# Eight modulation chunks ahead of the projections, and expert weights in paired loads of 2 MB

## The edit

- Eight chunks of w_ada, in four loads of 2 MB into four buffers of their own, come ahead of the first projection, where there were eleven loads of 1 MB through four buffers. The first two chunks of w_in are loaded behind the last of them, where two were still to follow. The tokens come after the first pair.
- The three chunks taken out move: two beside the phase gc of layer 0, one (number 15) to the transposes of queries and keys.
- The experts' weights come in loads of 2 MB, a pair of the six buffers each; a load waits until both chunks of its pair are split.
- In rounds 1 to 6 of an expert the second down chunk is split ahead of the inner product.

```diff
 ADA = NMOD * D // CC
-ADA_FIRST = ADA - 13
-ADA_SLOTS = 4
+ADA_FIRST = 8
+ADA_TURNS = 15
+X_AFTER = 3
...
-                        if j >= ADA_SLOTS:
-                            sp.wait_ge(ada_done, j - ADA_SLOTS + 1)
-                        ada_load(0, j, ada_first[:, j % ADA_SLOTS, :], ada_first_loaded[j % ADA_SLOTS])
-                        if j == ADA_FIRST - 3:
+                        if j % 2 == 0:
+                            sp.dma_start(ada_first[:, j // 2], A["w_ada"][0].rearrange("(t p) c -> p t c", p=P)[:, :, ds(j * CC, 2 * CC)]).then_inc(
+                                ada_first_loaded[j // 2], 16)
+                        if j == ADA_FIRST - 1:
                             load(name, l, 0, wait=False)
-                        if j == ADA_SLOTS - 1:
+                        if j == 1:
                             sp.dma_start(x[:, :, 0:SEQ], A["x_t"].rearrange("(k p) t -> p k t", p=P)).then_inc(x_loaded, 16)
...
+                if (name, l) == ("ag_b", 0):
+                    sp.wait_ge(ada_done, ADA_TURNS)
+                    ada_load(0, ADA_TURNS, ada_raw[:], ada_loaded)
...
             def moe_load(e, q, j, slot_, w, row, rows, col, cols):
-                sp.wait_ge(lo_done, q * MOE_N + (j + (DENSE_CHUNKS - MOE_RAW + 1)))
-                sp.dma_start(moe_slot(slot_).rearrange("p (t c) -> p t c", t=rows),
+                sp.wait_ge(lo_done, q * MOE_N + (j + 1 + (DENSE_CHUNKS - MOE_RAW + 1)))
+                sp.dma_start(moe_pair(slot_).rearrange("p s c -> p (s c)").rearrange("p (t c) -> p t c", t=rows),
...
-                for a in range(4):
-                    moe_load(e, q, j + a, (slot0 + a) % MOE_RAW, w_g if a < 2 else w_u, a % 2 * (KT // 2), KT // 2, c * EC, EC)
+                moe_load(e, q, j, slot0, w_g, 0, KT, c * EC, EC)
+                moe_load(e, q, j + 2, (slot0 + 2) % MOE_RAW, w_u, 0, KT, c * EC, EC)
...
-                for a in range(2):
-                    moe_load(e, q, j + a, (slot0 + a) % MOE_RAW, w_d, c * 4 + 2 * a, 2, 0, D)
+                moe_load(e, q, j, slot0, w_d, c * 4, 4, 0, D)
...
-                act.wait_ge(raw_loaded[slot_], hc * 16 if j < 2 else moe_loads(hc, slot_, 0))
+                act.wait_ge(raw_loaded[slot_ // 2 * 2], hc * 16 if j < 2 else moe_loads(hc, slot_, 0))
...
                     for j in range(2, 6):
                         moe_split(nn, j, j - 2)
-                        if j == 4:
-                            hidden(hc, nn + 4)
+                    hidden(hc, nn + 4)
...
+                if l == 0:
+                    ada(ADA_TURNS)
                 for g, (kind, t, a) in enumerate(turn_groups(l)):
...
+                    if (l, g) == (0, 4):
+                        ada_turn(ADA_TURNS, "early", 5)
```

More of the change, by code:

```diff
@@ L57 @@
 ADA = NMOD * D // CC
-ADA_PHASES = {"ag_a": 0, "q": 2, "kv": 4, "ag_b": 5, "attn_o": 7, "ga": 9, "conv_o": 11}
-ADA_FIRST = ADA - 13
-ADA_SLOTS = 4
+ADA_FIRST = 8
+ADA_TURNS = 15
+ADA_PHASES = ({"ag_a": 8, "q": 10, "kv": 12, "ag_b": 13, "attn_o": 16, "ga": 18, "gc": 20, "conv_o": 22},
+              {"ag_a": 11, "q": 13, "kv": 15, "ag_b": 16, "attn_o": 18, "ga": 20, "conv_o": 22})
+ADA_EARLY = ("ag_a", "q", "kv", "ag_b")
+X_AFTER = 3
 STRIP = 32
@@ L194, in build @@
         ada_raw = at("ada_raw", r1 + 94 * KB, [P, CHUNK])
-        ada_first_row = at("ada_first_row", r5, [P, 2, CC])
-        ada_first = at("ada_first", r3, [P, ADA_SLOTS, CHUNK])
+        ada_first_row = at("ada_first_row", r6 + 4 * KB, [P, 2, CC])
+        ada_late_row = at("ada_late_row", r1 + 92 * KB, [P, CC])
+        ada_first = at("ada_first", r2, [P, ADA_FIRST // 2, KT, 2 * CC])
         w_hi_3 = at("w_hi_3", top, [P, CHUNK], f32r)
@@ L256, in build @@
         cs_zeroed, cs_done = sem("cs_zeroed"), sem("cs_done")
-        ada_first_loaded = [sem(f"ada_first_loaded{a}") for a in range(ADA_SLOTS)]
+        ada_first_loaded = [sem(f"ada_first_loaded{a}") for a in range(ADA_FIRST // 2)]
         ada_loaded, ada_done, ada_copied, ada_turned, mods_done = (sem(n) for n in ("ada_loaded", "ada_done", "ada_copied", "ada_turned", "mods_done"))
@@ L294, in ada_row, with ada_place @@
         def ada_row(b):
-            return diag.rearrange("p t c -> p (t c)")[:, 0:CC] if b is None else ada_first_row[:, b, :]
+            if b == "early":
+                return diag.rearrange("p t c -> p (t c)")[:, 0:CC]
+            return ada_late_row[:] if b == "late" else ada_first_row[:, b, :]
+        def ada_place(name):
+            return "early" if name in ADA_EARLY else "late"
         def tokens(l):
@@ L327, in ada_number @@
         def ada_number(name, l, i):
-            if name in ADA_PHASES:
-                return i + (l * ADA + ADA_FIRST + ADA_PHASES[name])
+            if name in ADA_PHASES[l]:
+                return i + (l * ADA + ADA_PHASES[l][name])
             return i + (l + 1) * ADA if name == "ffn_up" else None
@@ L338, in moe_slot, with moe_pair @@
             return raw[:, slot_, :] if slot_ < 2 else moe_raw[:, slot_ - 2, :]
+        def moe_pair(slot_):
+            return raw[:, 0:2, :] if slot_ < 2 else moe_raw[:, slot_ - 2:slot_, :]
         def moe_parts(slot_):
@@ L404, in load_beside @@
                     else:
-                        ada_load(l, i + (ADA_FIRST + ADA_PHASES[name]), ada_raw[:], ada_loaded)
+                        ada_load(l, i + ADA_PHASES[l][name], ada_raw[:], ada_loaded)
             for name, l, chunks in PHASES:
@@ L409, in _ @@
                     for j in range(ADA_FIRST):
-                        if j >= ADA_SLOTS:
-                            sp.wait_ge(ada_done, j - ADA_SLOTS + 1)
-                        ada_load(0, j, ada_first[:, j % ADA_SLOTS, :], ada_first_loaded[j % ADA_SLOTS])
-                        if j == ADA_FIRST - 3:
+                        if j % 2 == 0:
+                            sp.dma_start(ada_first[:, j // 2], A["w_ada"][0].rearrange("(t p) c -> p t c", p=P)[:, :, ds(j * CC, 2 * CC)]).then_inc(
+                                ada_first_loaded[j // 2], 16)
+                        if j == ADA_FIRST - 1:
                             load(name, l, 0, wait=False)
-                        if j == ADA_SLOTS - 1:
+                        if j == 1:
                             sp.dma_start(x[:, :, 0:SEQ], A["x_t"].rearrange("(k p) t -> p k t", p=P)).then_inc(x_loaded, 16)
                             sp.dma_start(x[:, :, SEQ:TOK], A["ctx_t"].rearrange("(k p) t -> p k t", p=P)).then_inc(x_loaded, 16)
-                        if j != 1:
+                        if j != 0:
                             continue
@@ L503, in body @@
                     if j is not None:
-                        ada_copy(j)
+                        ada_copy(j, ada_place(name))
                     evacuate(i, n + 1, 1)
@@ L520, in _, with ada_copy @@
             nc.scalar.activation(cs[:, :, 0:2], cvec[:], ACT.Silu).then_inc(cs_done, 1)
-            def ada_copy(j, b=None):
+            def ada_copy(j, b):
                 act.wait_ge(ada_done, j + 1)
-                nc.scalar.activation(ada_row(b), ps[:, 4 + (b or 0), 0:CC], ACT.Copy).then_inc(ada_copied, 1)
+                nc.scalar.activation(ada_row(b), ps[:, 5 if b == 1 else 4, 0:CC], ACT.Copy).then_inc(ada_copied, 1)
             def squares(dst, src_, T, done):
@@ L562, in _ @@
                 if l == 0:
-                    for j in range(ADA_FIRST // 2):
+                    for j in range(X_AFTER):
                         ada_copy(j, j % 2)
@@ L570, in _ @@
                 if l == 0:
-                    for j in range(ADA_FIRST // 2, ADA_FIRST):
+                    for j in range(X_AFTER, ADA_FIRST):
                         ada_copy(j, j % 2)
@@ L619, in _ @@
                 for g, (kind, t, a) in enumerate(turn_groups(l)):
+                    if (l, g) == (0, 2):
+                        ada_copy(ADA_TURNS, "early")
                     act.wait_ge(turn_done, turn_base(l) + g + 1)
@@ L715, in moe_split @@
             def moe_split(n, h, j, slot_):
-                act.wait_ge(raw_loaded[slot_], moe_loads(h, slot_, j if isinstance(j, int) else slot_))
+                act.wait_ge(raw_loaded[slot_ // 2 * 2], moe_loads(h, slot_, j if isinstance(j, int) else slot_))
                 act.wait_ge(mm_done, n + (j - (MOE_PARTS - 1)))
@@ L838, in _, with ada_add @@
             dve.wait_ge(consts_loaded, 8 * 16)
-            def ada_add(j):
+            def ada_add(j, bank=6):
                 dve.wait_ge(ada_turned, j + 1)
-                V.tensor_tensor(mods[:, ds(j * 2, 2), :], ps[:, 6, 0:4].rearrange("p (t c) -> p t c", c=2),
+                V.tensor_tensor(mods[:, ds(j * 2, 2), :], ps[:, bank, 0:4].rearrange("p (t c) -> p t c", c=2),
                                 b_ada[:, ds(j * 2, 2)].unsqueeze(2).to_broadcast([P, 2, 2]), ALU.add).then_inc(mods_done, 1)
@@ L867, in norm @@
                 if nrm == 0:
-                    for j in range(ADA_FIRST // 2, ADA_FIRST - 2):
+                    for j in range(X_AFTER, ADA_FIRST - 2):
```

(21 more changed lines are left out.)

## The computation

```python
for l in range(2):
    mod_x = silu(c) @ w_ada[l] + b_ada[l]          # 6 x 1024: shift, scale and gate, twice
    mod_c = silu(c_ctx) @ w_ada[l] + b_ada[l]
    hx = modulate(rmsnorm(x, g_mix[l]), sh1, sc1)  # needs the first 2 x 1024 of mod_x
    px = hx @ w_in[l]                              # attention, convolution and gate inputs
    ...                                            # attention, convolution, gates, w_out: gt1
    tokens = modulate(rmsnorm(x, g_ffn[l]), sh2, sc2)
    y = swiglu(...) if l == 0 else moe_swiglu(...) # top 2 of 8 experts
    x = x + gt2 * y
# one block of 128 tokens of one expert e: 1024 -> 3584 -> 1024
(silu(xb @ w_g[e]) * (xb @ w_u[e])) @ w_d[e]
```

## The kernel as it stood

| | |
|---|---|
| median of 3 runs | 2669.51 us (2668.06 to 2669.59) |
| the profiled execution's own time, and its span | 2670.67 us, 2668.9 us |
| TensorE busy, VectorE, ScalarE | 91%, 69%, 52% |
| TensorE busy from 1480 to 2600 us | 1088.00 of 1120.00 us |
| VectorE and ScalarE there | 929.07 and 783.28 us |
| granted TensorE clock there | 1.00 of full speed |
| DMA share and rate there | 0.93, 336 GB/s |
| 40 equal slices from 1500 to 2600 us: DMA rate | 278 to 371 GB/s |
| slices of 2 us from 12 to 48 us: DMA rate | 339 (one of 317) to 349 GB/s |
| the last of them, from 48 to 50 us, and the next | 305 and 35 GB/s |
| a load of 1 MB of expert weights, from issue to landing | 7.0 us (median) |

### Profiler output for the unedited kernel

One profiled execution on the slowest core, in us unless ns is written; L12 is line 12 of the kernel. 1 busy time (PEld: TensorE's weight loads), 2 busy tenths in 40 slices (PEclk: granted clock), 3 DMA queues, 4 the chain that ended last, 5 costly groups with the idle time before them and its releaser, 6 DMA issues.

```text
span 2668.9 us, 35772 instructions
## 1 busy us (share of the span) xinstructions
PE 2429.7 (91%) x12864; PEld 1972.1 (74%) x12865; DVE 1838.4 (69%) x1970; ACT 1399.6 (52%) x1330; POOL 0.7 (0%) x8
## 2 busy tenths in 40 slices
PE   5998889798999997978887999999999999999997
PEld 2796567575887785966776777878787878787876
DVE  1477989554332334768954888888888787878886
ACT  2323643334333324446344676767676767677664
POOL 0000000000000000000000000000000000000000
PEclk9999999898999997989987999999999999999999
DMA  8332013222434232630443898989899989999994
GB/s 277 112 122 99 1 48 110 95 95 91 129 126 141 85 98 85 221 111 22 153 156 115 307 355 317 357 320 346 326 346 330 346 329 343 328 334 341 328 351 160
DMA packets 338951, 557.53 MB, mean 209 GB/s; under 512 B 9920, under 2 KB 177600, under 8 KB 338880
## 3 DMA queue, kind: packets, MB, share of 16 engines
q1 hardware_dynamic: 338880, 556.57, 59.8%
HBM read 555.49 MB, written 1.05 MB: 209 GB/s over the span
## 4 chain that ended last, share of the span: by engine, by line
PE 68%; DVE 20%; issue 5%; ACT 4%; DMA 1%; DVEq 1%; SPq 0%; ACTq 0%
PE ps L1307 55%; PE ps L1585 7%; DVE w_lo L1216 5%; DVE conv L966 4%; DVE w_lo L803 2%; DMA ada_first<-in_w_ada 1%; PE ps L1546 1%; DVE x L1240 1%; PE ps L1386 1%; DVE nbias L1010 1%; PE ps L1570 1%; DVE prob L1026 1%; ACT h_hi L551 1%; ACT normed L548 1%; DVE prob_more L1026 1%
## 5 line engine op out<-in xcount | busy, mean ns | idle before, releaser
L1216 DVE TENSOR_TENSOR w_lo<-moe_raw,w_hi 128x2048 fp32r<-128x2048 f32 x252 | 567.0, 2285 | 29.5 <-ACT w_hi L731 26.2
L731 ACT ACTIVATE w_hi<-moe_raw 128x2048 fp32r<-128x2048 f32 x216 | 413.7, 1919 | 140.9 <-PE ps L1307 96.7
L1307 PE MATMUL ps<-w_hi,xe_hi 128*128 128x512 f32 x1008 | 399.6, 396 | 18.1 <-DVE w_lo L1216 13.1
L1307 PE MATMUL ps<-w_lo,xe_hi 128*128 128x512 f32 x1008 | 393.8, 391 | 0.0
L1307 PE MATMUL ps<-w_hi,xe_lo 128*128 128x512 f32 x1008 | 393.6, 390 | 0.0
L1307 PE MATMUL ps<-h_hi,w_hi 128*128 128x512 f32 (+1 forms) x864 | 329.7, 382 | 66.2 <-DVE w_lo L803 43.8
L803 DVE TENSOR_TENSOR w_lo<-raw,w_hi 128x2048 fp32r<-128x2048 f32 x106 | 242.4, 2289 | 213.3 <-ACT w_hi L488 213.3
L1216 DVE TENSOR_TENSOR w_lo<-raw,w_hi 128x2048 fp32r<-128x2048 f32 x126 | 288.6, 2291 | 65.2 <-ACT w_hi L731 35.4
L1307 PE MATMUL ps<-h_lo,w_hi 128*128 128x512 f32 (+1 forms) x864 | 320.1, 370 | 0.0
L1307 PE MATMUL ps<-h_hi,w_lo 128*128 128x512 f32 (+1 forms) x864 | 319.3, 370 | 0.0
L488 ACT ACTIVATE w_hi<-raw 128x2048 fp32r<-128x2048 f32 x106 | 202.3, 1909 | 171.0 <-PE ps L1307 170.8
(11 more groups left out here) (262 smaller groups left out, 3531.6 us busy)
## 6 DMA issues: line engine op xcount, KB each, us to landing
moe_raw<-in_w_moe_down SPq DMA_DIRECT2D x126, 1024.0 KB, 7.0
moe_raw<-in_w_moe_gate SPq DMA_DIRECT2D x108, 1024.0 KB, 7.0
raw<-in_w_moe_up SPq DMA_DIRECT2D x108, 1024.0 KB, 7.0
raw<-in_w_in SPq DMA_DIRECT2D x44, 1024.0 KB, 5.1
ada_raw<-in_w_ada SPq DMA_DIRECT2D x37, 1024.0 KB, 5.7
raw<-in_w_moe_gate SPq DMA_DIRECT2D x18, 1024.0 KB, 7.2
moe_raw<-in_w_moe_up SPq DMA_DIRECT2D x18, 1024.0 KB, 7.3
ada_first<-in_w_ada SPq DMA_DIRECT2D x11, 1024.0 KB, 11.7
```

The lines of the kernel that those rows point to most:

```text
L731: nc.scalar.activation(moe_parts(slot_)[0], moe_slot(slot_), ACT.Copy).then_inc(hi_done, 1)
L1216: V.tensor_tensor(lo, moe_slot(slot_), hi.bitcast(f32), ALU.subtract).then_inc(lo_done, 1)
L1307: ins = mm(out, lhs, rhs, start=first and a == 0, stop=last and a == len(parts) - 1)
```

## Measured

The edit saved 1.9% of the run time.

| | before | after |
|---|---|---|
| median | 2669.05 us (4 runs) | 2618.92 us (4 runs, 2616.51 to 2622.73) |
| ratio, 95% interval | 1 | 0.9814 (0.9801 to 0.9828) |
| the profiled execution's own time, its span | 2670.67, 2668.9 us | 2618.62, 2616.8 us |
| first matmul of the projections | 65.3 us | 50.7 us |
| first expert matmul | 1468.3 us | 1456.5 us |

The change makes the kernel 50 us faster, and 52.1 us by the spans. The last three rows place them. The start wins 14.6 us, and 11.8 of these are left when the experts begin. From the first expert matmul to the last one of gate and up it took 1163.8 us before and takes 1124.2 us now: 39.6 us less.

A forecast was written before the change was run, and what follows sets the result against it. It took the load queue to bound the start, up to 50 us, and TensorE to set the pace among the experts. Sum: 2669.5 - 13 + 4 - 16 = 2644.5 us; predicted 2645 us, between 2633 and 2662.

The forecast's parts named there:

- The bound among the experts: Among the experts: TensorE sets the pace and waits for the low part of the second down chunk, 17.6 us in 42 rounds.
- The gain of the order, 16 us: Experts' rounds: splitting first readies the low part 1.6 us earlier, more than the 0.4 us missing; 16 us off.
- The start, 13 us: Start, queue-bound up to 50 us: last pair lands near 36 us, first normed block near 49 instead of 62; 13 us off.
- The three moved chunks, 4 us given back: Beside later work: each chunk costs TensorE 1.00 us and its turn 0.34 us, more at the transposes; 4 us back for three.
- bring nothing here by themselves: Experts' weights in paired loads: no gain by themselves, since no engine waits for a load there.
- cost slack: Experts' weights in paired loads: a load is issued a split later and lands as one.
- The feared case: Experts: 2 MB loads land too late for ScalarE, 63 rounds grow 0.5 us each, 2692 us; slower by over 0.2%: 0.06.
- a ceiling near the 371 GB/s of the fastest slice: Queue among the experts: a shorter round asks for about 366 GB/s, close to the 371 that the fastest slice shows.

## Looking back

### Why the prediction was right in direction and too small

**What made the kernel 50 us faster.** The main cause is the order of two operations of VectorE in a round of an expert: the second down chunk is split ahead of the inner product. With that alone in the kernel before, it took 2628.52 us against 2669.55, so 41 of the 50 us; the stage of the experts fell from 1163.8 to 1123.8 us. The new start alone took 2658.64 us, 11 us off. The paired loads of expert weights gave nothing: with loads of 1 MB in their place the changed kernel took 2618.28 us against 2618.92. Order alone and start alone add up to 52 us; the 2 us over the measured 50 lie within the scatter of the runs.

**The bound among the experts: right.** The prediction took TensorE as the pace setter there, held up by the low part of the second down chunk, which VectorE made after an inner product that it had waited for. With the new order no down matmul waits for it, and TensorE runs whole rounds without a release by another engine. Also right: the inner product, now behind the split and 1.3 us later, is early enough; no product waits for it.

**The gain of the order, 16 us: the step that failed.** The prediction took off 16 us, nearly all of the 17.6 us of idle time that the profile shows in 42 waits, as if that were the price of the stalls. The stage shrank by 39.6 us, and by 40.0 with the order alone. The price was about 0.7 us a stall, not 0.42. A matmul's record, whose end is modelled, is 0.39 us long, but the next one in a stream starts 0.227 us after it. Idle time is counted from the end of the record. The starts over a stall are 0.81 us apart, the next two 0.34. So 45 stalls (1465 us to the end) at 0.71 us are 32 us. The prediction also left out a second wait, that of the first gate matmul of round 2 in each of nine experts (rounds counted from 0). It fell from 13.1 to 6.7 us, 6.4 us less, as VectorE is through with its splits earlier; with the order alone it was 6.7 as well, and with the old order and all else changed 13.1. Together that is 38 us; the last 2 us or so are not placed. The price of a stall could have been worked out from the kernel before: 72 matmuls at 0.227 us and 0.44 us of transposes are 16.8 us, against a round of 17.5. The second wait stood in its profile.

The Trainium skill, "TensorE: Matmul & The Clock Gate", section "Step-by-step: what each phase is for", has this: in a stream the drain of a matmul lies under the fill of the next, and "a single isolated matmul (which can't hide its drain)" costs more. The trace fits it: a record of 0.39 us for one, 0.227 us from start to start in a stream, and the difference of 0.16 us is what the idle column lacks of the 0.58 us between the starts over a stall. As the ends are modelled, the 0.39 us is no measurement of one matmul alone.

**The start, 13 us: near in size, by another path.** The first matmul of the projections came 14.6 us earlier. The prediction had the last pair of modulation chunks landing near 36 us and setting the rest. But pairs came at 382 to 392 GB/s, not 349, so that the last landed near 33 us (an estimate from the rates), and its landing did not set the rest. From 22.62 us on the chain ran through VectorE's sums of squares, which held TensorE's first row of that pair to 35.09 us, and then through TensorE's rows, to the first normed block at 47.49 us, where 49 was forecast. That VectorE held the row until about the time forecast for the landing is luck. No run took the parts of the start apart (three chunks fewer, the projection's weights behind them, and the larger loads with their longer rows).

**The three moved chunks, 4 us given back: not contradicted, and not resolved.** The prediction charged 4 us for them beside later work. In the changed kernel 2.8 us were lost between the first projection and the first expert matmul. But four kernels that are alike in this stretch began the experts at 1453.1 to 1457.5 us, a scatter larger than that.

**The paired loads, "bring nothing here by themselves" and "cost slack": right.** ScalarE, which waited for no load among the experts before, waits 28 us for them in the changed kernel, off TensorE's path. With the old order and paired loads it waited 65 us, and the stage was 4 to 5 us longer than with loads of 1 MB (1168.0 us against 1163.2 and 1163.8). That is one trace; the times of the two kernels, 2661.78 and 2658.64 us, overlap in their runs. So a cost at the old order is likely and not shown. The feared case, every round longer by late loads, did not come, and neither did a limit of the queue: rounds of 16.82 us ran with either size of load. The prediction feared a ceiling near the 371 GB/s of the fastest slice. That was a mean over 27.5 us, not a ceiling: in slices of 0.5 us from 1700 to 1720 us the kernel before moved up to 451 GB/s.

The Trainium skill, "DMA: Bandwidth & Descriptors", section "Measured (HBM→SBUF, 128 partitions, SWDGE, issued from GpSimd)", puts loads of 1 MB or more at 75% of peak and above, with more for larger ones. The trace of the start fits it in direction, with loads issued from SyncE: 348 to 349 GB/s in loads of 1 MB and 382 to 392 in loads of 2 MB, though the rows are longer there as well. Among the experts a faster load can't be seen in the time, as TensorE sets the pace: the stage was 1124.5 us with 1 MB and 1124.2 with 2 MB.

### What to carry to other kernels

Price a stall of TensorE by starts, not by the idle column: take the distance of two starts over the stall less that within a stream, or a whole round less the sum of its streams. Here a wait shown as 0.42 us cost 0.7 us in 45 of 63 rounds. On the engine that feeds the bottleneck, put first what the bottleneck needs next, and behind it what is needed only a round later. A larger load gained nothing here, where no engine waited for one, and it took slack.

### What the runs showed of the hardware that was not expected

- A stream of float32r matmuls of 128 x 512, each with its own weights, started one every 0.227 us at a granted clock of 1.00. A stall of 0.42 us in the idle column took 0.70 to 0.71 us of the round: the starts over it were 0.81 us apart, the next two 0.34.
- With several loads in flight at the start, the queue moved loads of 2 MB with rows of 2 KB at 382 to 392 GB/s in slices of 2 us, and loads of 1 MB with rows of 1 KB at 348 to 349. Row length alone does not fix the rate: a single load of 1 MB with rows of 1 KB, with no other behind it, reached 372 to 398 GB/s in slices of 0.35 us (kernel before, 58 to 60 us).
- Among the experts of the changed kernel a load of 2 MB landed 7.9 to 8.5 us after its issue (medians by kind), and one of 1 MB in its place after 6.8 to 7.4 us, with 350 GB/s from 1500 to 2560 us in both: twice the bytes took about 1 us more.
